# Earlier tap diagonals and one more tensor tap, a per-head attention norm, and a split first product of the down projection

## The diff under test

Three edits. The convolution stage builds the diagonals of chunk c + 1 in step 3 of chunk c, and runs 25 taps on TensorE and 6 on VectorE. The last attention pass normalises the two heads of a tile at two places: head 0 where both were done, head 1 in the next odd block. In the last stage the chunks 20 and 21 of the first tile have a buffer state of their own (`lateB`), and the products of the first tile are issued as 20 matmuls and then 2, which alone depend on it.

```diff
@@ -360,7 +360,12 @@
             for b in range(2):
                 MEMSET(z[b][:], 0.0, zB[b])
             A_, G_, Y_ = (0, 1), (2, 3), (4, 5, 6)
-            NPE_TAPS = 24
+            NPE_TAPS = 25
+            def build_dg(cc):
+                bb = cc % 2
+                TT(dg[bb][:], cap(ident[:, 0:1], [[0, 31], [1, 128]]),
+                   cap(vcol(V_CW + cc * 31), [[1, 31], [0, 128]]), ALU.mult, [identB, vecsB], [dgB[bb]])
+
             for c in range(8):
                 b = c % 2
                 DMA("pool", [(wa[b][:], w_a_d[c])], waB[b], (), [waB[b]])
@@ -370,10 +375,12 @@
                     DMA("pool", [(wgA[:, 0:4], w_gA_d[:, 0:4]), (wgA[:, 4:8], w_gA_d[:, 4:8])], wgAB, (), [wgAB])
                 if c == 4:
                     DMA("pool", [(wv[:, 2 * q:2 * q + 2], w_v_d[:, 2 * q:2 * q + 2]) for q in range(4)], wvB, (), [wvB])
-                TT(dg[b][:], cap(ident[:, 0:1], [[0, 31], [1, 128]]),
-                   cap(vcol(V_CW + c * 31), [[1, 31], [0, 128]]), ALU.mult, [identB, vecsB], [dgB[b]])
+                if c == 0:
+                    build_dg(0)
                 for step in range(10):
                     tt = step
+                    if step == 3 and c + 1 < 8:
+                        build_dg(c + 1)
                     if tt < 8:
                         tsl = slice(tt * 512, (tt + 1) * 512)
                         MM(bank(A_[tt % 2]), [(wa[b][:, kc, :], uT[:, kc, tsl]) for kc in range(8)],
@@ -656,9 +663,13 @@
                     S.op("pe", lambda e: e.matmul(out, lhsT=l, rhs=r_, start=start, stop=True, skip_group_check=True),
                          reads, [PB[bkb]], True)
 
+                pend_norm = []
+
                 def back(c, kb, sl):
                     KP, koff, qoff, N = geom(c, kb)
                     base = c * (nb + 1)
+                    if pend_norm and kb % 2 == 1:
+                        norm_head(p, pend_norm.pop(), 1)
                     for h in range(2):
                         vl = vb[b][0:KP, base + kb, h, :]
                         if kb >= 1:
@@ -683,7 +694,8 @@
                         else:
                             TT(dst, dst, src, ALU.add, [PB[bk], osumB[0]], [osumB[0]], multi=True)
                         if inline_norm and G2 % 2 == 1:
-                            norm_tile(p, G2 // 2)
+                            norm_head(p, G2 // 2, 0)
+                            pend_norm.append(G2 // 2)
 
                 def front2(c, j, sl):
                     bks = SBK[sl]
@@ -726,6 +738,15 @@
                         ff(*blocks[i])
                     if i - LAG >= 0:
                         bb(*blocks[i - LAG])
+                while pend_norm:
+                    norm_head(p, pend_norm.pop(), 1)
+
+            def norm_head(p, tt, h):
+                tsl = slice(tt * 512, (tt + 1) * 512)
+                ACT(rl[64:128, :], osum[64:128, h, tsl], AF.Ln, [osumB[0]], [rlB])
+                ACT(rq[h][0:64, :], rl[64:128, :], AF.Exp, [rlB], [rqB[h]], scale=-1.0)
+                TT(at[64 * h:64 * h + 64, tsl], osum[0:64, h, tsl], rq[h][0:64, :], ALU.mult,
+                   [osumB[0], rqB[h]], [atB], multi=True)
 
             def norm_tile(p, tt):
                 tsl = slice(tt * 512, (tt + 1) * 512)
@@ -946,12 +967,20 @@
             std = [sb(st, "std5%d" % i, [128, 1], F32) for i in range(2)]
             rstd = [sb(st, "rstd5%d" % i, [128, 1], F32) for i in range(2)]
             ssqB, stdB, rstdB = [Buf(), Buf()], [Buf(), Buf()], [Buf(), Buf()]
+            lateB = Buf()
+
             def loadAct(tt):
                 b = tt % 2
                 if tt == 0:
                     DMA("sp", [(actt[0][:, NPRE:22], dap(act_scr, NPRE * 128 * S_LEN,
                                                          [[S_LEN, 128], [128 * S_LEN, 22 - NPRE], [1, 512]]))],
-                        acttB[0], actscrB[NPRE:22], [acttB[0]], multi=True)
+                        lateB, actscrB[NPRE:22], [lateB])
+                    return
+                if b == 0:
+                    DMA("sp", [(actt[b][:, 0:11], dap(act_scr, tt * 512, [[S_LEN, 128], [128 * S_LEN, 11], [1, 512]])),
+                               (actt[b][:, 11:22], dap(act_scr, 11 * 128 * S_LEN + tt * 512,
+                                                       [[S_LEN, 128], [128 * S_LEN, 11], [1, 512]]))],
+                        acttB[b], actscrB, [acttB[b], lateB])
                     return
                 DMA("sp", [(actt[b][:, 0:11], dap(act_scr, tt * 512, [[S_LEN, 128], [128 * S_LEN, 11], [1, 512]])),
                            (actt[b][:, 11:22], dap(act_scr, 11 * 128 * S_LEN + tt * 512,
@@ -974,8 +1003,14 @@
                     k = i % 2
                     hb = (i % 4) * 2
                     for half in range(2):
-                        MM(bank(hb + half), [(actt[b][:, kc, j * 128:(j + 1) * 128], wd[:, kc, half * 512:(half + 1) * 512])
-                                             for kc in range(22)], [acttB[b], wdB], [PB[hb + half]])
+                        prs = [(actt[b][:, kc, j * 128:(j + 1) * 128], wd[:, kc, half * 512:(half + 1) * 512])
+                               for kc in range(22)]
+                        if tt == 0:
+                            MM(bank(hb + half), prs[:NPRE], [acttB[b], wdB], [PB[hb + half]], start=True, stop=False)
+                            MM(bank(hb + half), prs[NPRE:], [lateB, wdB], [PB[hb + half]], start=False, stop=True,
+                               multi=True)
+                        else:
+                            MM(bank(hb + half), prs, [acttB[b], wdB], [PB[hb + half]])
                     TT(h2[k][:], ps[:, hb * 512:(hb + 2) * 512], ht[k][:], ALU.add,
                        [PB[hb], PB[hb + 1], htB[k]], [h2B[k]])
                     loadH(i + 2)
```

## The computation

```python
D_MODEL, BATCH, SEQ = 1024, 8, 4096
CONV_CH, CONV_WIDTH = 1024, 31
ATTN_GROUPS = ((128, 1), (512, 4), (2048, 16))   # window, dilation
D_FF, FFN_CONV_WIDTH = 2816, 3

u = rms_norm(h, norm_mix_g[l])
proj = u @ w_in[l]
conv_a, conv_gate, q, k, v, gate_logits = jnp.split(proj, split_idx, axis=-1)
z = conv_a * jax.nn.sigmoid(conv_gate)
z = depthwise_conv(z, conv_dw_w[l], conv_dw_b[l])            # 31 taps
z = jax.nn.silu(layer_norm(z, conv_ln_g[l], conv_ln_b[l]))
conv_out = z @ w_conv_out[l]
...
for g, (window, dilation) in enumerate(ATTN_GROUPS):
    o, lse = dilated_window_attention(...)                   # 8 heads of 64 each
mix_w = jax.nn.softmax(jnp.stack(lses, axis=0), axis=0)
attn = jnp.sum(mix_w[..., None] * jnp.stack(outs, axis=0), axis=0)
attn_out = attn.reshape(B, S, SLOT_WIDTH) @ w_attn_out[l]
gates = jax.nn.sigmoid(gate_logits + b_gate[l]).reshape(B, S, 2, D)
h = h + (gates[:, :, 0] * conv_out + gates[:, :, 1] * attn_out) @ w_out[l]
un = rms_norm(h, norm_ffn_g[l])
up = depthwise_conv(un @ w_up[l], ffn_dw_w[l], ffn_dw_b[l])  # 3 taps
a, val = jnp.split(up, 2, axis=-1)
h = h + (jax.nn.silu(a) * val) @ w_down[l]
...
return rms_norm(h, norm_final_g)
```

## Baseline

| | |
|---|---|
| Time, median of 2 runs | 3415.68 us |
| Profiled execution, its own time | 3412.28 us |
| Profiled execution, span of the slowest core | 3410.7 us |
| Spans of the 8 cores | 3395.1 to 3410.7 us |
| Mean granted TensorE clock of the cores | 0.927 to 0.931 |
| TensorE busy (matmul) | 3063.1 us, 90% |
| VectorE busy | 1754.9 us, 51% |
| ScalarE busy | 1001.7 us, 29% |
| GpSimd busy | 397.8 us, 12% |

### Profiler output for the unedited kernel

The page is one execution under the profiler, slowest core; times in us unless marked ns, Lnnn a source line. Parts: engine busy times, 40 slices in busy tenths (PEclk is TensorE's granted clock), DMA queues, the critical chain, the costliest instruction groups (busy, mean ns, idle before and its releaser), DMA issues. The chain is left out here.

```text
span 3410.7 us, 43928 instructions; the slowest of 8 cores (3395.1 to 3410.7 us)
## 1 busy us (share of the span) xinstructions
PE 3063.1 (90%) x14824; PEld 1384.5 (41%) x14824; DVE 1754.9 (51%) x2562; ACT 1001.7 (29%) x1682; POOL 397.8 (12%) x301
## 2 busy tenths in 40 slices
PE   3999999979999799898989389979999999997999
PEld 2434444434444344343433144434444444443444
DVE  5766666642222144756556434456666666662222
ACT  5111111122333233736454422212222222221111
POOL 4000000054434100000000023320000000000000
PEclk9999999989999887879796589999999999998999
DMA  6312000021212121222120264535111211124553
GB/s 201 57 42 56 19 19 19 13 78 53 83 49 75 41 39 27 38 32 38 25 34 18 47 174 151 153 107 106 44 50 38 54 40 41 53 62 161 182 179 133
DMA packets 203002, 241.32 MB, mean 71 GB/s; under 512 B 108448, under 2 KB 159776, under 8 KB 197408
## 3 DMA queue, kind: packets, MB, share of 16 engines
q1 hardware_dynamic: 187088, 198.13, 18.9%
q0 software_dynamic: 15696, 40.38, 7.5%
HBM read 188.47 MB, written 90.37 MB: 82 GB/s over the span
## 5 line engine op out<-in xcount | busy, mean ns | idle before, releaser
L207 DVE SCALAR_TENSOR_TENSOR ps<-t_z,t_vecs,ps 128x512 f32<-128x512 bf16 x448 | 336.6, 754 | 95.3 <-PE ps L224 54.1
L224 PE MATMUL ps<-t_z,t_dg 128*128 128x512 bf16 x1536 | 340.3, 379 | 0.1
L224 PE MATMUL ps<-t_uT,t_wua 128*128 128x512 bf16 x1408 | 334.3, 380 | 6.3 <-DMA t_wua<-w_ua 6.3
L224 PE MATMUL ps<-t_uT,t_wuv 128*128 128x512 bf16 x1408 | 334.3, 380 | 3.1 <-DVE t_uv L211 3.1
L224 PE MATMUL ps<-t_wd,t_actt 128*128 128x512 bf16 x1408 | 306.3, 381 | 16.5 <-DMA t_actt<-act_scr 16.5
L656 PE MATMUL ps<-t_pT,t_vb 128*128 128x128 bf16 (+2 forms) x1280 | 219.9, 298 | 84.5 <-DVE t_pT L196 71.3
L193 ACT ACTIVATE t_pT<-ps 128x512 bf16<-128x512 f32 (+1 forms) x404 | 223.8, 574 | 140.8 <-PE ps L224 106.4
L193 ACT ACTIVATE t_sa<-ps,t_vecs 128x512 f32<-128x512 f32 x176 | 121.3, 689 | 427.1 <-DVE ps L207 427.1
L211 DVE CAST t_uv<-ps 128x512 bf16<-128x512 f32 x176 | 122.1, 694 | 229.1 <-PE ps L224 229.1
L224 PEld LDWEIGHTS ps<-t_z,t_dg 128*128 128x128 bf16 x1536 | 149.0, 97 | 183.5 <-issue 1.9
L224 PEld LDWEIGHTS ps<-t_wd,t_actt 128*128 128x128 bf16 x1408 | 138.2, 98 | 184.6 <-issue 20.0
(11 more groups left out here) (114 smaller groups left out, 3910.3 us busy)
## 6 DMA issues: line engine op xcount, KB each, us to landing
t_xt<-x SPq DMA_DIRECT2D x64, 512.0 KB, 4.9
act_scr<-t_ab SPq DMA_DIRECT2D x22, 1024.0 KB, 3.9
t_actt<-act_scr SPq DMA_DIRECT2D x14, 1408.0 KB, 10.8
h_scr<-t_hT SPq DMA_DIRECT2D x32, 512.0 KB, 5.5
t_ht<-h_scr SPq DMA_DIRECT2D x32, 512.0 KB, 3.7
out<-t_ot SPq DMA_DIRECT2D x32, 512.0 KB, 2.8
v_scr<-t_vt SPq DMA_DIRECT2D x32, 390.0 KB, 2.4
y_scr<-t_yb SPq DMA_DIRECT2D x8, 1024.0 KB, 3.9
```

The source lines that it names most:

```text
L207: S.op("dve", lambda e: e.scalar_tensor_tensor(out=out, in0=in0, scalar=scalar, in1=in1, op0=op0, op1=op1), reads, writes, multi)
L224: ins = e.matmul(out, lhsT=l, rhs=r, start=(start and i == 0), stop=(stop and i == n - 1))
```

## On the chip

Run time went down by 1.4%.

The changed kernel took 3369.26 us (median of 7 runs), against 3415.28 us for the kernel before (median of 6 runs): 46 us less. The ratio is 0.9864, with a 95% interval of 0.985 to 0.9877.

The account below looks back on a forecast made before the run. The prediction took TensorE to bound the convolution stage, with its stops at the chunk boundaries. Savings of 32.8 (convolution) + 5 (last attention pass) + 4.3 (down projection) = 42 us gave 3374 us, range 3358 to 3392 us.

Parts of the forecast that it names:

- The waits at the chunk boundaries: Convolution stage: TensorE waits 5.24 us for z at each of seven chunk boundaries; with the early build no wait remains.
- The clock: Convolution, after each boundary wait: eight matmuls take 3.31 us instead of 1.89 us, 1.42 us lost each time.
- The extra tap: Convolution: TensorE gains a tap on 64 tiles, costing 64 x 0.216 = 13.8 us; VectorE loses a tap per tile.
- The sum for the convolution: Convolution stage: seven boundaries at 6.66 us cost 46.6 us, against 13.8 us for added taps; 32.8 us less.
- The warning that did not come true: Convolution: the build in step 3 stops TensorE as long as at the boundary, with the added tap on top; 3430 us.
- the slack: Convolution, step 3: a step lasts 8.9 us, VectorE fills 5.7 us; the build adds 4.3 us, making z late once, harmlessly.
- The attention normalisation: Last attention pass: splitting each tile's 2.8 us ScalarE block in two saves 0.6 us for each of eight tiles, 5 us.
- The down projection: Down projection: of a 16.5 us wait for late activations, 20 matmuls move ahead, 20 x 0.216 = 4.3 us saved.

## Review

### Why the prediction was right, and which of its terms were not

**The outcome and its main cause.** The prediction was 3374 us with a range of 3358 to 3392 us; measured were 3369.26 us. The main cause is the early build of the tap diagonals: made alone it took the kernel from 3413.05 us to 3380.8 to 3384.6 us (median 3382.3 us), about 31 us of the 46. It moved a VectorE instruction of 4.29 us away from the head of each channel chunk, where TensorE stood still until it was done. The normalisation by heads and the split first product of the down projection, without the convolution edits, took the kernel to 3402.3 us in one run, 10.7 us less.

**The waits at the chunk boundaries.** The prediction took all seven waits of 5.24 us (36.7 us) to vanish, because VectorE would lose the build and a tap per tile there. 3.9 us stayed. The step that failed is that VectorE alone held up `z`, the gated product that VectorE makes from the two projections of a step. When its last tap is done, ScalarE still evicts that tile and only then takes the sigmoid for `z`. In the kernel before this ran under the build and cost nothing. With the build moved away alone the waits came to 18.2 us, 2.6 us each; with the sigmoid put ahead of the eviction as well they fell to 7.9 us, and the convolution stage from 563.7 to 551.7 us. In the changed kernel, which keeps ScalarE's order, the tap moved to TensorE covers most of the rest: with a tap less per tile VectorE falls less far behind TensorE, and 3.9 us of waits remain. The Trainium skill, "Perfetto Trace Analysis", section "Tensor Engine Instruction (MATMUL, LD_WEIGHTS)", says in a remark that ScalarE and VectorE take their instructions strictly in order. The traces agree for ScalarE: the sigmoid of step 0 started at 168.72 us behind the eviction, and at 163.18 us when it was written ahead of it.

**The clock.** The prediction priced the slow matmuls after a boundary from one boundary, 3.31 us for eight instead of 1.89 us, 1.42 us each time or 9.9 us in all. That was too little, and it was the cheapest of the seven: by the start of the taps behind the projections, four boundaries of that core cost 1.4 to 1.6 us and three cost 2.7 us. The busy time of the two projections fell by 14.7 us over the stage (from 133.9 + 124.9 us to 122.6 + 121.5 us), and the granted clock of the stage rose from 0.97 to 1.00. The 4.8 us that the prediction had missed here made up for the 3.9 us of waits that stayed, and that was luck. The Trainium skill, "TensorE: Matmul & The Clock Gate", section "Part 1: The HAM clock gate", states that the array runs at one of two rates, 1.2 or 2.4 GHz, that the lower one is its default and that activity lifts it. The traces agree as to the two rates: after boundary waits of 3.2 us and more, matmuls of 512 columns start 0.427 us apart (their weight loads at 171.04, 171.47 and 171.89 us with the tap alone moved), and 0.216 us apart once the higher rate is back (24 in 5.35 us).

**The extra tap.** Its cost was right: 64 x 0.216 = 13.8 us on TensorE. The prediction set it down as a price of the change and credited it only with helping the boundary. In fact it buys back just what it costs. With 25 taps and nothing else the waits fell by 14.3 us (36.7 to 22.4 us) and the ratio was 0.999 (0.9978 to 1.0001); with the diagonals early the stage took 563.7 us with 24 taps and 561.5 us with 25. That VectorE's lighter load brings the gain is thus ruled out.

**The sum for the convolution** therefore held although its parts did not: predicted -36.7 - 9.9 + 13.8 = -32.8 us; measured -32.8 (waits) - 14.7 (clock) + 13.8 (tap) = -33.7 us, with 34.2 us between the stages of the two traces.

**The warning that did not come true.** The strongest way to a slower kernel was that the build stops TensorE in the middle of a chunk, 3430 us. The changed kernel's trace has no TensorE wait for `z` beyond the seven at the boundaries, the longest 0.8 us, and no wait on the diagonals. But the slack was smaller than the prediction had it. It let `z` be late because `z` is needed "only two steps later"; by the code the taps of a tile also read the `z` of the next tile, so `z` is needed one step later. In the changed kernel's trace the build ends at 187.85 us, the `z` of step 3 at 188.46 us, and the taps that need it start at 190.65 us: 2.2 us were left, where in the next step, without a build, it is 4.0 us (195.47 to 199.51 us).

**The attention normalisation** was put at 5 us, by an estimate of 0.6 us per tile. It gave 3.6 to 3.9 us on every core (from 95.3 to 95.5 us down to 91.6 or 91.7 us), some 0.5 us per tile. At the tile looked at, one wait of 3.3 us became two of 1.8 and 1.0 us: the same ScalarE work in two places, with an exponential for TensorE between them.

**The down projection** was put at 4.3 us: 20 matmuls at the full rate of 0.216 us, run ahead of the late activations. The wait fell by 7.9 us (16.5 to 8.6 us) and the stage by 7.5 us, between the slowest cores of the two traces; on the core that had waited least before (13.7 us) there were only 5 us to gain. The mis-sized term is the rate. After a wait of 9 us most of these matmuls run at half clock, 20 of them in 7.23 us, and that is nearly the whole time that was left of the late transfer: with the convolution left as before, only 0.18 us of waiting followed them. The slow matmuls were run in either kernel: in the kernel before, the first 61 behind the wait took 15.58 us, some 2.2 us more than at 0.216 us each. The change lets them run under the transfer.

**What stays open.** The three measured parts, 34.2, 3.8 and 7.5 us, make 45.5 us, which is within a microsecond of the 46 us between the medians. The untouched stages took 3.5 us more in the later trace; cores of one execution differ by 15 to 17 us anyway, and this was not followed up. Waits of 2.4 to 2.9 us mostly left the clock alone and sometimes did not; what decides it was not tried.

### What to carry to other kernels

When an instruction is taken off a boundary where the critical engine waits, list what the other engines do under it. The next in line here was a 0.69 us eviction in front of a sigmoid (0.6 us) on a third engine, so the wait fell by only 2.6 us where 4.3 us were removed. Turning the two round was worth 12 us at the stage, while moving one tap in thirty-one to the critical engine was worth about 2 us. The kernel with early diagonals, 24 taps on TensorE and the sigmoid first had a stage of 551.7 us, 9.8 us below the 561.5 us of the changed kernel; joined to the other two edits it should be faster than the changed kernel by about that much. That is an estimate from the two stages; the joined kernel was not run.

Price work that is moved under a wait at the rate it will really run at. Behind the 9 us wait ahead of the down projection, 20 matmuls took 7.23 us and not 4.3 us, so few matmuls cover more of a wait than their full rate suggests.

Before an instruction is moved into the middle of a stage, look up in the code who reads what it delays, and when. Here it was one step later and not two, and 2.2 us of slack were left.

### What was not expected of the hardware

The cost of a wait on TensorE was not in proportion to its length. Counted from the first projection behind a boundary wait to the start of the next taps (3.45 us at full rate), on the slowest core of each trace, seven boundaries each:

| Kernel | Waits, us | Boundaries that ran slow | Extra at one of these, us |
|---|---|---|---|
| changed kernel | 0.46 to 0.82 | none | |
| early diagonals, sigmoid first | 0.96 to 1.45 | none | |
| early diagonals alone | 2.42 to 2.93 | one | 1.7 |
| 25th tap alone | 3.19 to 3.20 | seven | 1.5 to 2.9 |
| kernel before | 5.07 to 5.31 | seven | 1.4 to 2.7 |

The slow matmuls cost 14.9 us over seven waits of 3.2 us and 14.4 us over seven of 5.2 us: the longer waits cost nothing more on top of their own length. On two other cores of the run with 3.2 us one of the seven waits was followed by matmuls at the full rate. The one slow boundary of the third row followed a wait of 2.56 us, shorter than the longest, 2.93 us, which was followed by none. Cutting seven waits from 5.24 to 2.6 us thus gave 32 us in the stage, and not the 18.5 us that the waits alone account for, since most of the slow matmuls went with them.
